# Dense rows multiplied without their norm factor, and last additions and squares by column halves ahead of the skipped job loop

### Which function is being tuned?

```python
def rms_norm(x, w):
    xf = x.astype(jnp.float32)
    y = xf * lax.rsqrt(jnp.mean(xf * xf, axis=-1, keepdims=True) + EPS)
    return (y * w.astype(jnp.float32)).astype(x.dtype)

def swiglu(h, w_gate, w_up, w_down):
    return (jax.nn.silu(h @ w_gate) * (h @ w_up)) @ w_down

# the layers in order
h = h + swa_sink_attention(rms_norm(h, a_norm[j]), ...)
h = h + swiglu(rms_norm(h, f_norm[j]), f_w_gate[j], f_w_up[j], f_w_down[j])
h = h + gated_deltanet(rms_norm(h, b_norm[j]), ...)
h = h + moe_swiglu(rms_norm(h, m_norm[j]), m_w_router[j], m_w_gate[j], m_w_up[j], m_w_down[j])
return rms_norm(h, final_norm)
```

### Which lines change?

In the dense layer the rows are turned as `h * gain`; `rstd` is applied to the gate's product inside the Silu (`scale=`), and to the up product as the scalar of the multiplication. The squares for `rstd` are taken behind the turning, into `prob`, unused by then. The PE turns tile 0 ahead of the last piece of the attention output instead of behind it, and tile 1 between the two first gate blocks of tile 0. VectorE writes the rows of tile 1 ahead of the low part of the second gate block.

At the end, the products of the last first job back into the rows and their additions to `h` stand ahead of the job loop, on TensorE and on VectorE, and `njobs` is loaded by TensorE ahead of the last down products. The additions go by column halves, both tiles of a half together, and ScalarE squares each half, behind its own job loop, into `ss_half`; GpSimd puts the two sums together. The order inside `back` and `add` of further jobs follows. The padding tile is smaller by the 8 columns that pad `ss_half`, so that later tiles lie where they lay.

```diff
@@ -120,11 +120,12 @@
         cst = sb("cst", [128, NCONST])
         col_w = sb("col_w", [128, NCOL])
         ss = sb("ss", [128, 5, TT])
+        ss_half = sb("ss_half", [128, 2, TT])
         ms = sb("ms", [128, 5, TT])
         rstd = sb("rstd", [128, 5, TT])
         neg_half = sb("neg_half", [128, 32])
         sw = sb("sw_split", [128, KD, 2, 16 + E], f32r)
-        sb("pad_stages", [128, 496])
+        sb("pad_stages", [128, 488])
         cols = col_w[:, 0:128]
         small_w = col_w[:, 128:NCOL].rearrange("p (k c) -> p k c", k=KD)
 
@@ -645,7 +646,16 @@
                 if st != "gdn":
                     continue
                 deltanet_pool()
-            norm("fin")
+            n = norm_no["fin"]
+            for t in range(TT):
+                s = slice(t, t + 1)
+                pool.wait_ge(ss_done, TT * n + t + 1)
+                link(nc.gpsimd.tensor_scalar(ss_half[:, 0, s], ss_half[:, 0, s], 1.0 / D, EPS, ALU.mult, ALU.add))
+            for t in range(TT):
+                s = slice(t, t + 1)
+                pool.wait_ge(ss_done, TT * n + TT + t + 1)
+                link(nc.gpsimd.tensor_scalar(ms[:, n, s], ss_half[:, 1, s], 1.0 / D, ss_half[:, 0, s], ALU.mult, ALU.add))
+                nc.gpsimd.tensor_tensor(rstd[:, n, s], ms[:, n, s], neg_half[:, s], ALU.pow).then_inc(rstd_done, 1)
 
 
         @block.scalar
@@ -729,6 +739,11 @@
                     nc.scalar.activation(probT[:, a % 2, 0:AG * (t + 1), :],
                                          PS[:, 6:7 + t, :].rearrange("p b (n q) -> p (b n) q", q=128), ACT.Copy)\
                         .then_inc(sem("probT_done"), 1)
+
+                def dense_square(t):
+                    n = norm_no["ffn"]
+                    act.wait_ge(h_done, TT * (n - 1) + t + 1)
+                    nc.scalar.activation(prob[:, t], h[:, t].rearrange("p (n k) -> p n k", n=AG), ACT.Square, accum_out=ss[:, n, t:t + 1]).then_inc(ss_done, 1)
 
                 def o_high(half, t):
                     act.wait_ge(sem("tile_ps"), 2 * half + t + 1)
@@ -786,19 +801,19 @@
                 probs_out(7)
                 o_high(1, 0)
                 o_high(1, 1)
-                norm_tile("ffn", 0)
+                turn_tile("ffn", 0)
                 split_high(act, f0 + 1)
-                turn_tile("ffn", 0)
-                norm_tile("ffn", 1)
+                dense_square(0)
+                turn_tile("ffn", 1)
                 split_high(act, f0 + 2)
-                turn_tile("ffn", 1)
+                dense_square(1)
                 split_high(act, f0 + 3)
 
             def ffn(n0):
                 def silu(n, r):
                     act.wait_ge(w_used, n + r * RAW)
                     for t in range(TT):
-                        nc.scalar.activation(fg[:, t], PS[:, t, :], ACT.Silu).then_inc(sem("f_silu_done"), 1)
+                        nc.scalar.activation(fg[:, t], PS[:, t, :], ACT.Silu, scale=rstd[:, norm_no["ffn"], t:t + 1]).then_inc(sem("f_silu_done"), 1)
 
                 def turned(c):
                     for t in range(TT):
@@ -806,6 +821,7 @@
                         nc.scalar.activation(faH[:, t], PS[:, 6 + t, :].rearrange("p (f q) -> p f q", f=4), ACT.Copy)\
                             .then_inc(sem("f_high_done"), 1)
 
+                act.wait_ge(rstd_done, TT * (norm_no["ffn"] + 1))
                 silu(n0 + 2, 0)
                 act.wait_ge(xs_done, TT * (norm_no["ffn"] + 1))
                 act.dma_start(b_gain, b_norm[0].partition_broadcast(128)).then_inc(loaded_gdn, 16)
@@ -1189,6 +1205,11 @@
                             step(r0 + i)
                         turned(r0 + NC - 1)
                         y_high(n0 + SUBS_FFN, r0)
+                for b in range(2):
+                    c = slice(CH * b, CH * b + CH)
+                    for t in range(TT):
+                        act.wait_ge(sem("added"), njobs * 4 + (TT * b + t + 1))
+                        nc.scalar.activation(xs[:, t, c], h[:, t, c], ACT.Square, accum_out=ss_half[:, b, t:t + 1]).then_inc(ss_done, 1)
 
             if "att" in stages:
                 attention(base["att"])
@@ -1402,6 +1422,7 @@
                 turn_o(1, 1)
                 out_piece(1, 0, 1, 3)
                 out_piece(1, 1, 0, 4)
+                turn_tile("ffn", xs, 0, xs_done, TT * norm_no["ffn"] + 1)
                 out_piece(1, 1, 1, 5)
 
             def ffn(n0):
@@ -1417,10 +1438,9 @@
                         last.then_inc(w_used, 1)
 
                 x0 = TT * norm_no["ffn"]
-                turn_tile("ffn", xs, 0, xs_done, x0 + 1)
                 first_gate(0, 0)
+                turn_tile("ffn", xs, 1, xs_done, x0 + 2)
                 first_gate(1, 0)
-                turn_tile("ffn", xs, 1, xs_done, x0 + 2)
                 first_gate(0, 1)
                 first_gate(1, 1)
 
@@ -1966,6 +1986,7 @@
                 def last_back(b):
                     o = [PS[:, 4 + 2 * t + b, :] for t in range(TT)]
                     c = slice(CH * b, CH * b + CH)
+                    pe.wait_ge(sem("added"), 1)
                     pe.wait_ge(sem("ys_high"), b + 1)
                     for t in range(TT):
                         nc.tensor.matmul(o[t], pickZ[:, t, :], yzH[:, c], start=True, stop=False)
@@ -1976,8 +1997,8 @@
                 def back(j):
 
                     pe.wait_ge(sem("ys_low"), j + 3)
-                    for t in range(TT):
-                        for b in range(2):
+                    for b in range(2):
+                        for t in range(TT):
                             o = PS[:, 4 + 2 * t + b, :]
                             nc.tensor.matmul(o, pickT[:, t, :], ysH[:, CH * b:CH * b + CH], start=True, stop=False)
                             last = nc.tensor.matmul(o, pickT[:, t, :], ysL[:, CH * b:CH * b + CH], start=False, stop=True)
@@ -2031,16 +2052,16 @@
                 pick_turned(1)
                 pe.wait_ge(sem("m_act_done"), E * NC)
                 turned()
+                pe.wait_ge(sem("jobs_done"), 1)
+                njobs = pe.value_load(jobs[0:1, NJ:NJ + 1], min_val=E, max_val=JOBS)
                 pe.wait_ge(sem("m_low_done"), E * NC)
                 last_down(n0 + 4, E * NC - 1)
-
-                pe.wait_ge(sem("jobs_done"), 1)
-                njobs = pe.value_load(jobs[0:1, NJ:NJ + 1], min_val=E, max_val=JOBS)
+                last_back(0)
+                last_back(1)
                 with pe.Fori(E, JOBS) as j:
                     with pe.If(j < njobs):
                         r0 = j * NC
-                        pe.wait_ge(sem("ys_low"), 2)
-                        pe.wait_ge(sem("added"), 4 * j)
+                        pe.wait_ge(sem("added"), 4 * j + 4)
                         turn_in(j)
                         pick_turned(j - (LAST - 1))
                         pe.wait_ge(sem("gather_low"), j + 1)
@@ -2054,9 +2075,6 @@
                         pe.wait_ge(sem("m_low_done"), r0 + NC)
                         down(n0 + SUBS_FFN - 2, r0, False, True)
                         back(j - E)
-                pe.wait_ge(sem("added"), njobs * 4)
-                last_back(0)
-                last_back(1)
 
             if "att" in stages:
                 attention(base["att"])
@@ -2205,10 +2223,8 @@
                 def norm_tile(t):
                     n = norm_no["ffn"]
                     dve.wait_ge(loaded_att, 48)
-                    dve.wait_ge(rstd_done, TT * n + t + 1)
-                    dve.wait_ge(h_done, t + 1)
-                    V.scalar_tensor_tensor(out=xs[:, t], in0=h[:, t], scalar=rstd[:, n, t:t + 1], in1=f_gain[:],
-                                           op0=ALU.mult, op1=ALU.mult).then_inc(xs_done, 1)
+                    dve.wait_ge(h_done, TT * (n - 1) + t + 1)
+                    V.tensor_tensor(xs[:, t], h[:, t], f_gain[:], ALU.mult).then_inc(xs_done, 1)
 
                 split_low(dve, n0 + 3)
                 biased(0, 0)
@@ -2264,12 +2280,12 @@
                 added(1, 0, 0)
                 o_low(1, 1)
                 added(1, 0, 1)
+                norm_tile(0)
                 added(1, 1, 0)
-                norm_tile(0)
+                turn_tile("ffn", 0)
                 added(1, 1, 1)
-                turn_tile("ffn", 0)
+                norm_tile(1)
                 split_low(dve, f0 + 1)
-                norm_tile(1)
                 turn_tile("ffn", 1)
                 split_low(dve, f0 + 2)
                 split_low(dve, f0 + 3)
@@ -2280,7 +2296,8 @@
                     dve.wait_ge(w_used, n + r * RAW)
                     for t in range(TT):
                         dve.wait_ge(sem("f_silu_done"), 2 * c + t + 1)
-                        V.tensor_tensor(fa[:, t], PS[:, 2 + t, :], fg[:, t], ALU.mult).then_inc(sem("f_act_done"), 1)
+                        V.scalar_tensor_tensor(out=fa[:, t], in0=PS[:, 2 + t, :], scalar=rstd[:, norm_no["ffn"], t:t + 1], in1=fg[:, t],
+                                               op0=ALU.mult, op1=ALU.mult).then_inc(sem("f_act_done"), 1)
 
```

(21 more changed lines are left out.)

### What does the profiler show before the change?

The page is one execution under the profiler, slowest core; times in us unless marked ns, Lnnn a source line. Parts: engine busy times, 40 slices in busy tenths (PEclk is TensorE's granted clock), DMA queues, the critical chain, the costliest instruction groups (busy, mean ns, idle before and its releaser), DMA issues.

```text
span 1530.9 us, 22174 instructions
## 1 busy us (share of the span) xinstructions
PE 1498.3 (98%) x8236; PEld 1257.3 (82%) x8236; DVE 1210.4 (79%) x947; ACT 974.9 (64%) x789; POOL 143.4 (9%) x159
## 2 busy tenths in 40 slices
PE   7999999999999999999999999999999999999996
PEld 6778888889998888888888888888888888888885
DVE  6764555556885568888888888888888889888987
ACT  5545333345654357777777777777777777777774
POOL 1021000002233129200000000000000000000100
PEclk9999999999999999999999999999999999999998
DMA  9349555554421229999999999999999999999992
GB/s 367 110 151 404 192 186 189 192 167 151 153 77 64 98 98 368 404 405 392 367 379 398 372 374 393 377 365 396 375 379 384 375 378 381 380 383 356 426 390 95
DMA packets 90971, 455.05 MB, mean 297 GB/s; under 512 B 7712, under 2 KB 8112, under 8 KB 47920
## 3 DMA queue, kind: packets, MB, share of 16 engines
q1 hardware_dynamic: 83984, 430.86, 74.3%
q0 software_dynamic: 6080, 22.29, 3.6%
q10 hardware_dynamic: 864, 1.29, 0.2%
HBM read 438.68 MB, written 15.73 MB: 297 GB/s over the span
## 4 chain that ended last, share of the span: by engine, by line
PE 93%; DVE 3%; DMA 1%; ACT 1%; issue 1%; POOL 0%; SPq 0%; DVEq 0%; POOLq 0%; ACTq 0%
PE PS L343 28%; PE PS L345 28%; PE PS L344 28%; PE PS L1568 2%; PE PS L1938 2%; DMA w_raw<-in_a_w_qkv 1%; DVE w_low L335 1%; PE PS L1322 1%; PE PS L1296 0%; PE PS L1548 0%; PE PS L1989 0%; ACT w_high L331 0%; PE PS L1311 0%; PE PS L1529 0%; PE PS L1445 0%
## 5 line engine op out<-in xcount | busy, mean ns | idle before, releaser
L335 DVE TENSOR_TENSOR w_low<-w_raw,w_high 128x2048 fp32r<-128x2048 f32 x406 | 930.1, 2294 | 193.0 <-ACT w_high L331 192.3
L331 ACT ACTIVATE w_high<-w_raw 128x2048 fp32r<-128x2048 f32 x406 | 777.7, 1918 | 295.8 <-PE PS L345 290.8
L343 PE MATMUL PS<-w_high,x_high 128*128 128x512 f32 x1264 | 501.4, 397 | 5.3 <-DVE x_low L2112 2.1
L345 PE MATMUL PS<-w_high,x_low 128*128 128x512 f32 x1264 | 493.2, 390 | 0.0
L344 PE MATMUL PS<-w_low,x_high 128*128 128x512 f32 x1264 | 492.4, 390 | 0.0
L343 PEld LDWEIGHTS PS<-w_high,x_high 128*128 128x128 f32 x1264 | 237.4, 188 | 56.4 <-DVE w_low L335 4.0
L345 PEld LDWEIGHTS PS<-w_high,x_low 128*128 128x128 f32 x1264 | 237.3, 188 | 50.8
L344 PEld LDWEIGHTS PS<-w_low,x_high 128*128 128x128 f32 x1264 | 237.6, 188 | 46.8
L343 PE MATMUL PS<-w_high,m_act_high 128*128 128x512 f32 x448 | 175.0, 391 | 1.6 <-DVE m_act_low L2758 1.6
L345 PE MATMUL PS<-w_high,m_act_low 128*128 128x512 f32 x448 | 174.4, 389 | 0.0
L344 PE MATMUL PS<-w_low,m_act_high 128*128 128x512 f32 x448 | 174.4, 389 | 0.0
(11 more groups left out here) (324 smaller groups left out, 1222.8 us busy)
## 6 DMA issues: line engine op xcount, KB each, us to landing
w_raw<-in_m_w_blocks SPq DMA_DIRECT2D x336, 1024.0 KB, 7.2
w_raw<-in_b_w_in SPq DMA_DIRECT2D x16, 1024.0 KB, 5.5
w_raw<-in_f_w_gate SPq DMA_DIRECT2D x14, 1024.0 KB, 5.0
w_raw<-in_f_w_up SPq DMA_DIRECT2D x14, 1024.0 KB, 5.1
w_raw<-in_f_w_down SPq DMA_DIRECT2D x14, 1024.0 KB, 4.9
x_slots_dram<-zeros POOLq DMA_DIRECT2D x12, 512.0 KB, 8.0
w_raw<-in_a_w_qkv SPq DMA_DIRECT2D x5, 1024.0 KB, 17.5
w_raw<-in_a_w_o SPq DMA_DIRECT2D x4, 1024.0 KB, 14.7
```

Source lines behind the costliest of these rows:

```text
L331: nc.scalar.activation(WH[:, n % SPLIT, :], W[:, n % RAW, :], ACT.Copy).then_inc(hi_done, 1)
L335: nc.vector.tensor_tensor(WL[:, n % SPLIT, :], W[:, n % RAW, :], WH[:, n % SPLIT, :].bitcast(f32), ALU.subtract).then_inc(lo_done, 1)
L343: nc.tensor.matmul(o, sH, mH, start=first, stop=False)
L345: return nc.tensor.matmul(o, sL, mH, start=False, stop=last)
```

### How fast was the old version?

| | |
|---|---|
| time, median of 3 runs | 1532.29 us (1531.81 to 1534.0) |
| profiled execution: its own time, its span | 1532.5 us, 1530.9 us |
| TensorE (PE) busy | 1498.3 us, 98% of the span |
| VectorE (DVE) busy | 1210.4 us, 79% |
| ScalarE (ACT) busy | 974.9 us, 64% |
| GpSimd (POOL) busy | 143.4 us, 9% |
| chain that ended last, by engine | PE 93%, DVE 3%, DMA 1%, ACT 1%, issue 1% |
| expert matmul chunks run (L2754) | 56, which is 8 jobs of 7 |

### Faster or slower?

Change in run time: -0.33%.

The changed kernel takes 1527.83 us (median of 10 runs, 1526.47 to 1529.81), the one before 1532.98 us in the same series (1531.56 to 1534.55). The ratio is 0.9967, with a 95% interval of 0.9959 to 0.9975: 5.1 us faster, between 3.8 and 6.3 us. The profiled executions have spans of 1530.9 us before and 1525.0 us after.

A forecast was written before the change was run, and what follows sets the result against it. The prediction took TensorE to bound nearly the whole span. It summed 1.4 us at the dense layer and 2.4 us at the end to 3.8 us, forecasting 1528.5 us, with a range of 1526.4 to 1530.4 us.

The forecast's parts named there:

- the dense layer's term: Ahead of the dense layer: 2.1 us of TensorE waits for turned rows go, about 0.7 us comes back, 1.4 us won.
- the end's term: At the kernel's end: scaled output starts near 1523.1 us, its four pieces end near 1526.1, not 1528.47; 2.4 us counted.
- the rows of tile 0 ready just ahead of TensorE: At the dense layer: tile 0's rows are there at 98.5 us, just before TensorE finishes the piece at 98.8.
- 0.7 us of wait given back: Second gate block's low part, at the dense layer: ready about 107.2 us, while TensorE wants it at 106.5.
- the shift would last: Behind the dense layer: nothing waits for weights, so the 1.4 us won there should last.
- The additions were forecast to end 3.4 us earlier: At the end: four additions of about 0.7 us follow the last low part (1517.89), ending near 1520.8, not 1524.24.
- The step that failed: At the end: VectorE skips its loop behind the additions, at TensorE's 2.3 us, so scaled output starts near 1523.1 us.
- the half squares: At the end, behind the additions: squaring by halves cuts some 0.4 us more.

### Why was the prediction right in its way and too small at the end?

The forecast was 1528.5 us in a range of 1526.4 to 1530.4, from 1.4 us won at the dense layer and 2.4 us at the end, 3.8 us together. Measured was 1527.83 us, 5.1 us faster (3.8 to 6.3): inside the range, with the dense layer's term right and the end's term too small.

**The main cause.** TensorE stood idle in three places, and the change fills them. At the end the products of the last job back into the rows stood behind the loading of the job count and a job loop that this input skips: 2.29 us idle, and then eight matmuls at the lower clock. With products and additions ahead of the loop, the stretch from the last down products to the end fell from 20.1 to 16.4 us, 3.75 us. At the dense layer TensorE waited twice 1.07 us for the low part of a tile it had just turned; with tile 0 turned ahead of the last attention piece and tile 1 between two gate products, both waits went and one of 0.71 us came: 1.55 us between the same two events of each trace. The sum is 5.3 us, against 5.1 us in the timed runs.

**The dense layer: right in mechanism and size.** The forecast had the rows of tile 0 ready just ahead of TensorE, both waits gone, and 0.7 us of wait given back since VectorE writes the rows of tile 1 ahead of the low part of the second gate block. The trace has the rows ready 0.5 us ahead, and a wait of 0.71 us. It also said that the shift would last: down to the last down products the distance stayed at 1399.3 before and 1399.1 us after. The order of turning is what wins. With the rows unscaled but the orders of TensorE and VectorE as before, both waits of 1.07 us came back, with a third of 0.79 us since ScalarE kept its new order, and the kernel was 2.8 us slower than the changed one. That unscaled rows are needed for the earlier turning is worked out and was not run. In the kernel before, TensorE reached the place of the new turning at 98.99 us, and the norm factor of tile 0 was ready only at 99.27 (98.71 and 0.56 us of GpSimd). With the 1.28 us of the scaled row product the rows could not have been there before 100.55, an estimated wait of 1.6 us.

**The end: mis-sized, 2.4 us forecast, 3.75 measured.** The additions were forecast to end 3.4 us earlier, and in the traces they end 3.70 us earlier, counted from the last down products. The step that failed is the next one: it charged VectorE 2.3 us, the idle time of TensorE, for skipping its own job loop behind the additions, ahead of the output. The output started 1.34 us behind the last addition, and it was GpSimd's norm factor that it waited for. With VectorE's loop taken out altogether it started after 1.33 us, and the last output piece ended at the same distance (13.81 against 13.82 us). The skip costs nothing there, since it runs in the time of that wait. Counted from the last down products, the forecast had the additions end at 10.0 us, the output start at 12.3 and end at 15.3; measured were 9.75, 11.08 and 13.82. Of the 1.5 us at the end 1.0 us is this charge, and the other 0.5 us are smaller misses before and behind it. The price itself was also read wrongly from TensorE's 2.29 us of idle time. With TensorE's products alone put back behind its loop, 1.31 us of idle time returned, and the last output piece ended 1.05 us later. The other 1.0 us belongs, by difference, to waiting for and loading the job count; that part was not measured alone. The Trainium skill, "Advanced Engine Details and Errata", section "Control Flow Timing", gives about 108 ns for a compare-and-branch and 51 ns for a plain branch. By it three skipped turns, taken as two comparisons and one branch each, are estimated at 0.8 us; 1.31 us was measured, and the measurement decides.

**The clock, which no step of the forecast had.** In the kernel before, the eight matmuls behind the idle time ran at a granted clock of 0.50, the level of 1.2 GHz, and took 3.55 us (1518.82 to 1522.37). In the changed kernel they follow the down products directly, at 2.4 GHz, and take 2.31 us with their waits for the low parts (1514.23 to 1516.54). With products back behind the loop and 1.31 us idle the clock stayed up, and they took 2.06 us. Stretches of the three traces (us, then busy us and number of instructions of TensorE's matmuls, its weight loads, VectorE, ScalarE and GpSimd, then the granted clock, the DMA share and GB/s), before, after, and with the products behind the loop:

```profile
1519.00:1520.00 1.00, 1.00 (x3) 0.81 (x4) 0.00 (x0) 0.00 (x0) 0.00 (x0) 0.50 0.00 0
1520.00:1521.00 1.00, 1.00 (x4) 0.80 (x3) 0.45 (x1) 0.00 (x0) 0.00 (x0) 0.50 0.00 0
...
1514.00:1516.00 2.00, 2.00 (x9) 1.24 (x8) 1.33 (x3) 0.60 (x1) 0.00 (x0) 1.00 0.00 0
...
1514.00:1518.00 4.00, 2.69 (x12) 1.81 (x11) 2.33 (x5) 0.76 (x2) 0.00 (x0) 1.00 0.02 4
```

From the first of these matmuls to the end of the last addition it is 5.42 us before, 4.16 after, and 3.77 with the products behind the loop. So the 3.70 us by which the additions end earlier are 2.44 us of earlier start and 1.26 us of a shorter way behind it, and this second part goes with the clock (the order of the additions does not matter for it: tile by tile, at the full clock, the same way took 4.19 us). The forecast reached nearly the same end without it, since it counted four additions at full pace from VectorE's last low part on. The Trainium skill, "TensorE: Matmul & The Clock Gate", section "Wait — 56ns, not 53.3ns?", states 426.7 ns from start to start of matmuls of 512 columns at the lower clock; the trace agrees, with 0.43 us a matmul before.

**The halves: right for the squares, wrong for the end.** The forecast gave the half squares 0.4 us. From the last addition to the end of the last square it is indeed 0.75 us, not 1.18. But the four output pieces run 2.74 us without a pause from the first factor on, and a whole-tile square gives the first factor sooner. With whole tiles the last piece ended only 0.14 us later.

**What the timed runs of the parts add.** The dense part alone was 3.2 us faster (1.8 to 4.8), the end's part alone 2.9 us (1.5 to 4.3), together more than the 5.1 us of both, though the intervals allow the sum. The runs of the kernel before lie in two groups about 2 us apart that go with the mean granted clock: of 40 runs, those at 0.996 took 1534.2 us on average, those at 0.997 1532.1. The dense part alone had a mean of 0.9975 against 0.9966 before, an estimated 1.4 us of 1530; that would leave 1.8 us, near the 1.5 us of the trace, but no trace shows it. The cause of the groups stays open. One trace, with the rows unscaled and the old orders, shows a fall to 0.57 between 562 and 566 us, and the way from the dense layer to the last down products is 1.7 us longer in it (1400.8 against 1399.1 us). The trace of the dense part alone, whose execution took 1531.2 us and so was also one of the longer ones, has no such fall. Its clock was low only behind the 2.44 us of idle time at the end.

### What carries over to other kernels?

Work that the end waits for belongs ahead of a loop that the input skips, and this holds first for the engine that is busy to the last: TensorE stood idle for 2.29 us there, of which the skipped loop alone brought back 1.31, while VectorE's skip hid in a wait for another engine. Before an idle time is charged to another engine, look at what else lies in it and at what that engine waits for at the new place. Where an idle time ahead of matmuls goes, look at their pitch too: at the lower clock they took 0.43 us each, at the full one 0.23.

### What did the runs show of the hardware?

- TensorE's granted clock fell behind 2.29 us of TensorE's idle time in the kernel before, and 2.44 us in the kernel with the dense part alone, and did not behind 1.31 us with the products behind the loop (each in one trace).
- It can fall in the middle of dense work too. Behind 4.5 us of matmuls of 128, 16 and 8 columns without a gap the clock was 0.57 over 4 us in one trace, and 1.00 behind the same matmuls in the kernel before. Those that ran in the fall took 0.63 us each where the others took 0.39.
- GpSimd's operations on one column vary: `ms` for the dense layer took 1.96 us before in one case and 0.19 us in another, and `rstd` 2.49 us and 0.55 us after. Spans on GpSimd are rough in these profiles. None of them held TensorE up at the dense layer, where `rstd` is now needed only by the Silu and the product behind it.
